# A decoder layer rewritten with the model dimension on the partitions: host-transposed x, stationary weights in 1 MB blocks, norms applied to products

## The chip, the core and the metric

One core of one Trainium2 chip runs one launch of the kernel. The metric is the device time of that launch in microseconds (us). The engines are named as in the profile: PE is TensorE (PEld its weight loads), DVE is VectorE, ACT is ScalarE, POOL is GpSimd, SP is SyncE, which issues nearly all transfers; PSUM is the memory that PE writes and SBUF the working memory.

## The reference, cut to what matters

The layer has 256 tokens of width 2048 in float32. Sixteen heads of three kinds (6 sliding-window, 4 block-sparse, 6 differential, written A, B, C below) share one table of relative-position biases. A mixture of 32 experts picks two experts for each token; a gated embedding and a final norm follow.

```python
def rms_norm(x, g):
    y = xf * lax.rsqrt(jnp.mean(xf * xf, axis=-1, keepdims=True) + EPS)
    return (y * g.astype(jnp.float32)).astype(x.dtype)
...
u = rms_norm(h, g_mix[i])
proj = u @ w_in[i]
...
# A: logits + bias, softmax with a sink;  B: causal blocks;  C: probs[0] - lam * probs[1], normed
h = h + jnp.concatenate([ya, yb, yc], axis=-1) @ w_out[i]
h = h + hier_moe(rms_norm(h, g_ffn[i]), w_group[i], w_expert[i], w1[i], w3[i], w2[i])
h = h + jax.nn.sigmoid(rms_norm(h, g_ple[i]) @ w_ple_gate[i]) * (p[i] @ w_ple_proj[i])
return rms_norm(h, g_final)
```

## The kernel before, in words

**Precision.** A float32 product is made of three faster ones: each weight block `W` and each activation `u` is cast to a rounded `whi`, `uhi` by ACT (line 645, 653) and the rest `wlo`, `ulo` is subtracted by DVE (line 838, 847). PE adds `whi·uhi + whi·ulo + wlo·uhi` in PSUM. One block of 1 MB (2048 float32 in each of 128 partitions) is thus one ACT cast, one DVE subtraction and 48 matmuls of 256 columns.

**Stages.** (1) SP loads x with the tokens on the partitions; its squares, the norm, and 32 transposes by PE give `uhi`, `ulo`. (2) 40 blocks of `w_in`, 128 output columns each, are projected one after the other (`project`, lines 1217 to 1219), weights stationary. Between blocks PE does the small steps of the heads: head a has its logits and softmax beside block START[a], its probabilities transposed one block later, and so on; START of the first head is 3. All matmuls of PE stand in one written order, and so do the instructions of each other engine; a wait holds everything behind it on that engine. (3) 16 half blocks of `w_out` (lines 1294 to 1296) with the tokens stationary. (4) Routing: the new h is normed and transposed, two small products and a chain of small DVE steps choose the experts; the products with `w_ple` (line 1343) stand between them. (5) A loop of 8 turns of four experts; each expert takes 12 blocks of 1 MB through a ring of 16 slots, 384 MB in all, each slot refilled by SP when PE has used it. (6) The tail: the result of the loop is normed and transposed again (`L1487`), 16 half blocks of the gate's weights follow (lines 1294 to 1296 again), then the sigmoid, two products and the add per 256 columns, their squares, the final norm, and 8 stores of 256 KB.

**The bias rows.** PE makes the 16 rows of the bias (384 values each) from the table; DVE copies them to SBUF; two stores by SP write each row 128 times into a DRAM buffer, 6 rows first, 10 rows then (line 494); POOL reads a head's 128 by 256 biases from there (line 584). SP's order is:

```python
store_rows(0, 0, SWA_HEADS)
for n in range(4, 6):
    fill_proj(n)
sp.wait_ge(bias_loaded[0], 16)
store_rows(1, SWA_HEADS, HEADS)
for n in range(6, N_PROJ):
    fill_proj(n)
```

The fills of blocks 6 and on stand behind both stores and behind the load of the first head's bias.

**The first gate block's rest** is made by POOL while DVE adds the loop's last results into h (line 615); DVE makes the other 15.

Of the kernel before, what the change touches and what calls it, by code (L numbers as in the profile page):

```python
# [20 lines left out]
F32 = mybir.dt.float32  # L35
# [17 lines left out]
EXPERTS = GROUPS * PER_GROUP  # L53
DE = 512
# [8 lines left out]
HEAD_RING = 8  # L63
# [12 lines left out]
C_END = C_POW + 4  # L76

# [16 lines left out]

# [67 lines left out]
HALF_READY = max(ORDER.index(a) for a in range(HEADS // 2)) + 1
assert ORDER[-1] >= HEADS // 2 and HALVES[2] == (0, 1)


D_PROJ = 0
D_OUT = D_PROJ + N_PROJ
D_PLE = D_OUT + N_OUT
D_GATE = D_PLE + N_OUT
NORM_FILLS = KT // 2  # L170


def layer(nc, A, out):

    with ExitStack() as ctx:
# [4 lines left out]

# [5 lines left out]
        RING_AT = base  # L186
        U_AT = RING_AT + HEAD_RING * SLOT * 4
# [3 lines left out]
        at = [H_AT + 16 * KB]  # L191
# [4 lines left out]
        def sb(name, shape, dt=F32):  # L196
# [9 lines left out]
        hp = place("hp", [P, TT, KT, P], U_AT)  # L206
        ring_u = place("ring_u", [P, 2 * SLOT], U_AT + 16 * KB)
        x_junk = place("x_junk", [P, TT, D], U_AT)
        ple_weights = ring_u[:, :].rearrange("p (g k n) -> p g k n", g=2, k=2)

        yhi = place("yhi", [P, HEADS, S], Y_AT, F32R)
        ylo = place("ylo", [P, HEADS, S], Y_AT + 16 * KB, F32R)
        ring_y = place("ring_y", [P, 4 * SLOT], Y_AT)


        ring_w = place("ring_w", [P, 2 * SLOT], W_AT)
        tokT = place("tokT", [P, KT, P], W_AT + 16 * KB)
        hT = place("hT", [P, 4, 2, S], W_AT + 16 * KB)
        ple0 = place("ple0", [P, D], W_AT + 24 * KB)
        gate_junk = place("gate_junk", [P, TT, D], W_AT)  # L220
        gate_sig = place("gate_sig", [P, 2, TT, 256], W_AT)

        whi = [[place(f"whi{p}{i}", [P, SLOT], o + 8 * KB * i, F32R) for i in range(HI_RING)]
               for p, o in enumerate((W_AT, Y_AT))]
        wlo = [place(f"wlo{i}", [P, SLOT], RING_AT + 8 * KB * i, F32R) for i in range(HEAD_RING)]
        h = place("h", [P, TT, D], H_AT)
# [7 lines left out]
        sq = sb("sq", [P, 4, TT, N_OUT])  # L234
        sumsq = sb("sumsq", [P, 4, TT])
        rstd = sb("rstd", [P, 4, TT])
        lam = sb("lam", [P, 4, HD // 2])
        small = sb("small", [P, 64])
        sinks = sb("sinks", [P, SWA_HEADS])
        nsinks = sb("nsinks", [P, SWA_HEADS])  # L240
        subg = sb("subg", [P, 2])
        work = sb("work", [P, 5632])
# [17 lines left out]
        qkv = {b: [work[:, 768 + 512 * i:1024 + 512 * i], work[:, 1024 + 512 * i:1280 + 512 * i]]  # L260
               for i, b in enumerate("qkv")}

        v_raw = work[:, 3712:3968]
        qkv["k"].append(work[:, 3968:4224])
        qkv["v"].append(work[:, 4224:4480])
        probs = work[:, 2304:3072].rearrange("p (m k) -> p m k", m=2)
        probsT = work[:, 3072:3456]
        head_out = work[:, 3456:3712].rearrange("p (t d) -> p t d", t=TT)
        choice = work[0:BUCKETS + 1, 3712:3712 + 2 * REL]
        rows_sb = work[:, 4480:4480 + 2 * REL]  # L270
        table = work[0:BUCKETS + 1, 5248:5248 + HEADS]
        diag = work[:, 5312:5312 + 2 * P].rearrange("p (t c) -> p t c", t=TT)
        junk = work[:, 5056:5312]
        wg_raw = work[:, 4480:4480 + KT * GROUPS]
        we_raw = work[:, 4544:4544 + KT * EXPERTS]
# [12 lines left out]
        rlT = work[0:GROUPS + EXPERTS, 0:S]  # L288
        rt = work[:, 1024:1024 + 16 * 64].rearrange("p (n t e) -> p n t e", n=16, t=TT)
        pT = work[:, 3072:3584].rearrange("p (k t) -> p k t", k=TT)  # L290
        p_tok = work[:, 2560:3072].rearrange("p (t c) -> p t c", t=TT)
        gl = rt[:, 0, :, 0:GROUPS]
        el, cand, one1, one2, masked = (rt[:, i, :, :] for i in (1, 2, 3, 4, 5))
# [17 lines left out]
        o4 = work[:, 0:2048]  # L311
        sel = work[:, 2048:2304].rearrange("p (t c) -> p t c", t=TT)
        selg = work[:, 2304:2560].rearrange("p (t c) -> p t c", t=TT)
        selgT = work[:, 2560:2816]
        esig, sig1, sig, hmul, hid, hidT = (work[:, 2816 + P * i:2944 + P * i] for i in range(6))
        ple = [ple0[:, :], work[:, 3584:5632]]

        g_fin = work[:, 0:2048]


        x_loaded = [sem(f"x_loaded{i}") for i in range(TT)]
        cst_loaded = sem("cst_loaded")
        table_masked = sem("table_masked")
        table_loaded = sem("table_loaded")
        small_loaded = sem("small_loaded")
        SMALL_LOADS = 8
        router_loaded = sem("router_loaded")
        slot_loaded = [sem(f"slot_loaded{i}") for i in range(RING)]
        ring_used = sem("ring_used")
        whi_ready = sem("whi_ready")  # L330
        wlo_ready = sem("wlo_ready")
        half_used = sem("half_used")
        g_mix_loaded = sem("g_mix_loaded")
        norm_ready = sem("norm_ready")
        norm_taken = [sem(f"norm_taken{i}") for i in range(2)]
        v_filled = sem("v_filled")
        v_ready = sem("v_ready")
        scaled = sem("scaled")
        rows_filled = sem("rows_filled")
        rows_copied = sem("rows_copied")  # L340
        rows_stored = [sem(f"rows_stored{i}") for i in range(2)]
        bias_loaded = [sem(f"bias_loaded{i}") for i in range(2)]
        chunk_squares = [sem(f"chunk_squares{i}") for i in range(4)]
        sumsq_ready = [sem(f"sumsq_ready{i}") for i in range(4)]
        mean_done = sem("mean_done")
        rstd_done = sem("rstd_done")
# [1173 lines left out]
```

## Time and profile before

| | us |
|---|---|
| median of 3 runs (1507.53 to 1510.22) | 1509.64 |
| span of the profiled execution, first to last instruction | 1506.8 |
| PE busy in it | 1118.4 (74%) |
| DVE, ACT, POOL busy | 455.5, 294.7, 26.2 |
| moved | 492.6 MB, mean 327 GB/s |

The chain of work that ended last is 49% PE and 42% transfers: the kernel is a row of stages, some limited by PE, one long one by transfers, some by neither. The median lies 2.8 us above the span of the profiled execution; a span compares with a span, and 2.8 us are added to compare with a run.

### The profile page before, as it was taken

To read this page: it belongs to the slowest core of one execution; us is meant where nothing else is said; L and a number is where in the kernel's file an instruction comes from. 1 tells how busy PE (TensorE), PEld (TensorE's weight loads), DVE (VectorE), ACT (ScalarE), POOL (GpSimd) and SP (SyncE) were. 2 spreads that over 40 slices of the span, in tenths; PEclk is the share of its full clock that TensorE was granted. 3 is DMA by queue.
4 is the path that set the end of the run, shared out by engine and by line. 5 is a ranking of instruction groups with operands and counts; after the bars stand their busy time and mean duration, and the time that the engine had idled before them with its cause. 6 is when DMAs were issued, how large, how long until landed. Compare 5 with 4: busy or idle time off the path is not lost.

```text
span 1506.8 us, 23398 instructions
## 1 busy us (share of the span) xinstructions
PE 1118.4 (74%) x9796; PEld 770.5 (51%) x9796; DVE 455.5 (30%) x812; ACT 294.7 (20%) x531; POOL 26.2 (2%) x47
## 2 busy tenths in 40 slices
PE   6439999999998668668558558557657756756997
PEld 6429999999976224224224224224223312422896
DVE  4117556545523121112013103103102112111663
ACT  5115444444311000000000000000000000001652
POOL 0000000000000000000000000000000000000100
PEclk9669999999999788788878968889888879978998
DMA  8479565557577999999999999999999999999831
GB/s 218 80 171 243 153 175 169 156 170 232 195 278 282 422 421 421 422 422 422 422 422 422 422 422 422 422 422 422 422 422 422 422 422 422 422 422 403 278 113 56
DMA packets 177870, 492.60 MB, mean 327 GB/s; under 512 B 9195, under 2 KB 125931, under 8 KB 128284
## 3 DMA queue, kind: packets, MB, share of 16 engines
q1 hardware_dynamic: 176716, 488.19, 84.9%
q0 software_dynamic: 1104, 3.70, 0.8%
q8 instruction: 37, 0.61, 0.2%
q14 instruction: 13, 0.11, 0.0%
HBM read 486.62 MB, written 5.24 MB: 326 GB/s over the span
## 4 chain that ended last, share of the span: by engine, by line
PE 49%; DMA 42%; DVE 3%; SPq 3%; issue 1%; ACT 1%; DVEq 0%; POOLq 0%; ACTq 0%; POOL 0%
DMA ring_y<-in_w 16%; DMA ring_w<-in_w 13%; DMA ring_a<-in_w 8%; PE bank L1431 7%; PE bank L1217 4%; PE bank L1218 4%; PE bank L1219 4%; PE bank L1294 4%; PE bank L1476 4%; PE bank L1296 4%; PE bank L1295 4%; PE bank L1466 4%; PE bank L1417 4%; DMA ring_a<-in_w_in 2%; DMA bias_rows<-work 2%; SPq L524 2%
## 5 line engine op out<-in xcount | busy, mean ns | idle before, releaser
L1431 PE MATMUL bank<-ring_a,tokT 128*32 128x256 f32 x2048 | 148.4, 442 | 84.0 <-DMA ring_a<-in_w 76.3
L1217 PE MATMUL bank<-uhi,whi 128*128 128x256 f32 x640 | 186.1, 291 | 0.0
L1218 PE MATMUL bank<-ulo,whi 128*128 128x256 f32 x640 | 182.5, 285 | 0.0
L1219 PE MATMUL bank<-uhi,wlo 128*128 128x256 f32 x640 | 182.5, 285 | 0.0
L838 DVE TENSOR_TENSOR wlo<-ring_a,whi 128x2048 fp32r<-128x2048 f32 x71 | 160.7, 2282 | 67.6 <-ACT whi L645 67.5
L645 ACT CAST whi<-ring_a 128x2048 fp32r<-128x2048 f32 x72 | 136.9, 1906 | 122.6 <-DMA ring_a<-in_w_in 70.6
L1431 PEld LDWEIGHTS bank<-ring_a,tokT 128*32 128x32 f32 x2048 | 76.9, 123 | 147.4 <-issue 122.2
L1111 DVE TENSOR_SCALAR work<-work 128x128 f32<-128x128 f32 x32 | 7.2, 224 | 410.1 <-ACT work L763 410.1
L763 ACT ACTIVATE work<-bank 128x128 f32<-128x128 f32 x32 | 8.9, 277 | 613.9 <-PE bank L1431 613.9
L1431 PE MATMUL bank<-ring_y,tokT 128*32 128x256 f32 x1024 | 82.2, 475 | 57.9 <-DMA ring_y<-in_w 57.9
L1217 PEld LDWEIGHTS bank<-uhi,whi 128*128 128x128 f32 x640 | 124.5, 195 | 0.1
L1218 PEld LDWEIGHTS bank<-ulo,whi 128*128 128x128 f32 x640 | 124.4, 194 | 0.1
L1219 PEld LDWEIGHTS bank<-uhi,wlo 128*128 128x128 f32 x640 | 124.2, 194 | 0.0
L1117 DVE COPY work<-bank 32x512 f32<-32x512 f32 x64 | 43.7, 683 | 204.7 <-PE bank L1466 203.7
L1466 PE MATMUL bank<-ring_a,work 128*32 128x512 f32 x512 | 86.7, 826 | 9.9 <-ACT work L765 6.3
L1431 PEld LDWEIGHTS bank<-ring_y,tokT 128*32 128x32 f32 x1024 | 42.3, 130 | 98.2 <-issue 88.8
L1417 PE MATMUL bank<-work,hp 128*128 128x128 f32 x512 | 67.5, 290 | 15.4 <-DVE work L1095 15.4
L1417 PEld LDWEIGHTS bank<-work,hp 128*128 128x128 f32 x512 | 62.7, 201 | 29.4 <-DVE work L1095 21.1
L1294 PE MATMUL bank<-whi,uhi 128*128 128x256 f32 x256 | 72.7, 284 | 0.7 <-DVE ulo L847 0.7
L1294 PE MATMUL bank<-whi,yhi 128*128 128x256 f32 x256 | 72.8, 285 | 0.0
L1296 PE MATMUL bank<-whi,ulo 128*128 128x256 f32 x256 | 72.4, 283 | 0.0
L1295 PE MATMUL bank<-wlo,uhi 128*128 128x256 f32 x256 | 72.4, 283 | 0.0
(199 smaller groups left out, 1420.9 us busy)
## 6 DMA issues: line engine op xcount, KB each, us to landing
ring_a<-in_w SPq DMA_DIRECT2D x192, 1024.0 KB, 26.5
ring_y<-in_w SPq DMA_DIRECT2D x96, 1024.0 KB, 26.5
ring_w<-in_w SPq DMA_DIRECT2D x48, 1024.0 KB, 27.4
ring_u<-in_w SPq DMA_DIRECT2D x48, 1024.0 KB, 25.9
ring_a<-in_w_in SPq DMA_DIRECT2D x40, 1024.0 KB, 6.3
ring_a<-in_w_out SPq DMA_DIRECT2D x16, 1024.0 KB, 5.4
ring_a<-in_w_ple_gate SPq DMA_DIRECT2D x16, 1024.0 KB, 10.3
h<-in_x SPq DMA_DIRECT2D x2, 1024.0 KB, 6.0
```

The lines of the kernel that those rows point to most:

```text
L645: nc.scalar.copy(hi_of(n)[:, :], slots(n % HEAD_RING)).then_inc(whi_ready, 1)
L838: V.tensor_tensor(wlo[n % HEAD_RING][:, :], slots(n % HEAD_RING), hi_of(n)[:, :].bitcast(F32), ALU.subtract).then_inc(wlo_ready, 1)
L1217: mm(o, hi[:, k, :], uhi[:, k, :], start=k == 0, stop=False)
L1218: mm(o, hi[:, k, :], ulo[:, k, :], start=False, stop=False)
L1219: last = mm(o, lo[:, k, :], uhi[:, k, :], start=False, stop=k == KT - 1)
L1294: mm(o, xhi[:, kk, ts], hi[:, k, :], start=first, stop=False, skip_group_check=True)
L1295: mm(o, xhi[:, kk, ts], lo[:, k, :], start=False, stop=False, skip_group_check=True)
L1296: last = mm(o, xlo[:, kk, ts], hi[:, k, :], start=False, stop=end, skip_group_check=True)
L1417: last = mm(bank[2 + i % 2][:, k * P:(k + 1) * P], hp[:, t, 4 * i + k, :], sel[:, t, :], start=t == 0, stop=t == TT - 1)
L1431: last = mm(bank[x % 2][SLOTS * j:SLOTS * (j + 1), 0:2 * P] .rearrange("p (m f) -> p m f", m=2), tokT[:, 4 * quarter + k, SLOTS * x:SLOTS ...
L1466: last = mm(bank[5 + x % 2][SLOTS * q:SLOTS * (q + 1), :], hidT[:, SLOTS * j:SLOTS * (j + 1)], w[:, q * 512:(q + 1) * 512], start=j == 0, ...
L1476: mm(bank[2 + i % 2][:, :], selgT[:, t * P:(t + 1) * P], o4[:, q * 512:(q + 1) * 512], start=True, stop=True).then_inc(scatter_filled, 1)
```

## The change

The host now lays out x, p and all weights but the experts' so that the model dimension lies on the partitions and each block is one piece of 8 KB in each partition; the result is transposed back on the host. h stays in that layout, so the 32 transposes ahead of the projections and of the gate fall away. `uhi`, `ulo` (and in the tail `ghi`, `glo`) are x times the gain, without the norm; the norm is applied to what comes out: to K by a row `rbc` spread over the partitions, to the logits by a factor `rs`, to V by ACT. Sums of squares are made by POOL, with a small product of PE (`token_sums`) over the partitions. All matmuls of the dense blocks keep their number, 48 of 256 columns per 1 MB, but weights are stationary everywhere: out and gate are 16 blocks of 128 columns. START of the first head is 4.

The bias rows are now stored once each (two small stores) and one transfer from DRAM to DRAM spreads them, 16 rows 128 times:

```diff
-            store_rows(0, 0, SWA_HEADS)
-            for n in range(4, 6):
-                fill_proj(n)
-            sp.wait_ge(bias_loaded[0], 16)
-            store_rows(1, SWA_HEADS, HEADS)
-            for n in range(6, N_PROJ):
-                fill_proj(n)
...
+            for n in range(3, 6):
+                fill_dense(n)
+            for i, (h0, h1) in enumerate(((0, SWA_HEADS), (SWA_HEADS, HEADS))):
                 sp.wait_ge(rows_copied, i + 1)
...
+                sp.dma_start(bias_row[h0:h1, :], rows_t[0:h1 - h0, i * REL:(i + 1) * REL]).then_inc(rows_stored[i], 16)
+            fill_dense(6)
+            for i in range(2):
+                sp.wait_ge(rows_stored[i], 16)
+            sp.dma_start(bias_rows, bias_row.unsqueeze(1).broadcast_to([HEADS, P, REL])).then_inc(rows_spread, 16)
+            fill_dense(7)
...
+            pool.wait_ge(rows_spread, 16)
             load_bias(0)
```

POOL squares x ahead of the start (four products of 1024 columns, then adds of 2048, 1024, 512 and 256), squares and adds h in the out blocks, and adds the squares that ACT makes of h in the tail (seven adds of 512 columns, then 15 of 256).

Routing takes its logits one piece of h at a time, two small matmuls inside the loop over the out blocks, three pieces behind:

```diff
+            for m in range(3, N_OUT):
+                pe.wait_ge(h_ready, m - 2)
+                pe.wait_ge(wlo_ready, N_PROJ + m)
+                out_heads(m, 0, HEADS, True)
+                route(m - 3)
+
+
+            for m in range(N_OUT - 3, N_OUT):
+                route(m)
+            for i in range(8):
...
+            token_sums(1, [acc])
```

The loop over the experts keeps its matmuls, its ring and its 384 MB; which slots are filled first, and the copies behind `w2` (`o4`, now with a stride), are changed.

In the tail DVE makes the rests of the first three gate blocks and `glo` in turn; PE takes these three blocks together, k by k, and then one block at a time. ACT and DVE have one loop over the 16 blocks:

```diff
+            for c in range(KT):
+                if c + HI_RING < KT:
+                    split_hi(N_HEAD + c + HI_RING, turns)
+                act.wait_ge(gate_taken, c + 1)
+                nc.scalar.activation(sig_t[:, c % 2, :], sig_t[:, c % 2, :], ACT.Sigmoid).then_inc(sig_ready, 1)
+                act.wait_ge(gated, c + 1)
...
+                nc.scalar.activation(sqg[:, c % 2, 0:S], h[:, c, :], ACT.Square).then_inc(o_squared, 1)
...
+            for c in range(KT):
+                if c + HI_RING < KT:
+                    split_lo(N_HEAD + c + HI_RING)
+                dve.wait_ge(gate_ready, c + 1)
+                sg = sig_t[:, c % 2, :]
+                V.tensor_tensor(sg, bank[GATE_BANK[c % 4]][:, 0:S], rbc[:, :], ALU.mult).then_inc(gate_taken, 1)
+                dve.wait_ge(sig_ready, c + 1)
+                link(V.tensor_tensor(sg, sg, ple[:, c, :], ALU.mult))
+                V.tensor_tensor(h[:, c, :], sg, h[:, c, :], ALU.add).then_inc(gated, 1)
```

Behind the last block stand `token_sums`, a spread of the last norm over the partitions, 16 DVE products of 256 columns and 4 stores of 512 KB.

**The start of SP's queue.** `ring_a` holds the weight blocks; `work`, `rows_t` and `bias_row` hold bias rows, `bias_rows` the 128 copies. Before:

```order
L457 DMA ring_a<-in_w_in 128x16x128 x2
L494 DMA bias_rows<-work 768x1x384
L457 DMA ring_a<-in_w_in 128x16x128 x2
L494 DMA bias_rows<-work 1280x1x384
L457 DMA ring_a<-in_w_in 128x16x128 x34
```

and now:

```order
L456 DMA ring_a<-in_w_in 128x2048 x3
L477 DMA bias_row<-rows_t 6x384
L477 DMA bias_row<-rows_t 10x384
L456 DMA ring_a<-in_w_in 128x2048
L481 DMA bias_rows<-bias_row 2048x1x384
L456 DMA ring_a<-in_w_in 128x2048 x33
```

The two stores of many copies from SBUF became two stores of single rows and one spread of all 2048 copies, with two more fills ahead of them.

**DVE behind the expert loop.** `wlo` are the rests of gate blocks, `ulo` and `glo` those of the activations. Before:

```order
L1123 TENSOR_TENSOR h<-bank,h 128x512
L1125 MEMSET small 128x1
L847 SCALAR_TENSOR_TENSOR ulo<-bank,gT_84,uhi 128x256 x8
L838 TENSOR_TENSOR wlo_73<-ring_a,whi_69 128x2048
L847 SCALAR_TENSOR_TENSOR ulo<-bank,gT_84,uhi 128x256 x8
L838 TENSOR_TENSOR wlo_74<-ring_a,whi_70 128x2048
```

and now:

```order
L1070 TENSOR_TENSOR h<-bank,h 128x512
L794 TENSOR_TENSOR wlo_52<-ring_a,whi_74 128x2048
L1078 SCALAR_TENSOR_TENSOR glo<-h,vec,ghi 128x256 x4
L794 TENSOR_TENSOR wlo_53<-ring_a,whi_75 128x2048
L1078 SCALAR_TENSOR_TENSOR glo<-h,vec,ghi 128x256 x4
L794 TENSOR_TENSOR wlo_54<-ring_a,whi_76 128x2048
```

The first block's rest, POOL's work before, stands on DVE behind the loop's last add, and three rests stand among the activations' parts.

**ACT in the gate blocks.** `whi` are casts of gate blocks, `gate_sig` and `sig_t` the sigmoids, the rows with `<-h` the squares. Before:

```order
L645 CAST whi_71<-ring_a 128x2048
L792 ACTIVATE gate_sig<-bank,rstd 128x256 x2
L638 ACTIVATE tokT,sq<-h 128x256 x2
L645 CAST whi_68<-ring_a 128x2048
L645 CAST whi_69<-ring_a 128x2048
L792 ACTIVATE gate_sig<-bank,rstd 128x256 x2
```

and now:

```order
L642 CAST whi_74<-ring_a 128x2048
L769 ACTIVATE sig_t<-sig_t 128x256
L775 ACTIVATE sqg<-h 128x256
L642 CAST whi_75<-ring_a 128x2048
L769 ACTIVATE sig_t<-sig_t 128x256
L775 ACTIVATE sqg<-h 128x256
```

Each cast now stands behind the square of the block four back, which waits for DVE's add of that block.

## Rows read from the trace of the kernel before

**Rows 1.** Stages: PE, PEld, DVE, ACT, POOL busy (count), clock, transfer share, GB/s

```profile
22.70:104.69 81.99, 34.55 (x258) 34.00 (x257) 19.06 (x29) 15.13 (x21) 2.52 (x5) 0.71 0.58 117
104.69:433.00 328.31, 328.31 (x2727) 324.81 (x2726) 178.34 (x288) 145.79 (x244) 14.55 (x29) 0.99 0.65 188
433.00:465.00 32.00, 29.92 (x161) 21.39 (x160) 14.14 (x58) 9.65 (x30) 0.90 (x2) 1.00 0.71 279
465.00:1388.30 923.30, 609.92 (x5768) 282.39 (x5772) 170.97 (x334) 53.16 (x126) 0.00 (x0) 0.83 1.01 420
1388.30:1506.80 118.50, 104.98 (x828) 98.38 (x820) 65.90 (x88) 58.35 (x91) 7.12 (x6) 0.96 0.49 158
```

**Rows 2.** Chain that ended last, start to 130 us: start, duration, what

```profile
21.76 34.64 DMA bias_rows<-work
56.69 5.78 DMA work<-bias_rows
62.49 0.81 SPq L494
63.35 36.73 DMA ring_a<-in_w_in
...
104.69 0.21 PE bank L1217
```

**Rows 3.** POOL in order of time: start, duration, what [idle before <-releaser]

```profile
97.11 0.54 POOL L584 DMA_DIRECT2D work<-bias_rows  x1 [39.67 <-DMA bias_rows<-work]
```

**Rows 4.** DMA issues: tile<-source, engine, count, KB each, us to landing

```profile
ring_a<-in_w_in SPq DMA_DIRECT2D x40, 1024.0 KB, 6.3
```

**Rows 5.** PE, a piece of the last out half block, 33 matmuls: start, duration, what

```profile
428.96 0.28 PE L1294 MATMUL bank<-whi,yhi 128*128 128x256 f32 x1
...
432.81 0.28 PE L1296 MATMUL bank<-whi,ylo 128*128 128x256 f32 x1
```

**Rows 6.** PE in the routing gap: start, duration, what

```profile
448.26 5.45 PE L1343 MATMUL bank<-ring_u,work 128*128 128x256 f32 x24
...
453.96 0.38 PE L1388 MATMUL bank<-work,cst 128*128 128x32 f32 x2 [0.25 <-DVE work L1042]
...
455.07 7.15 PE L1343 MATMUL bank<-ring_u,work 128*128 128x256 f32 x32
```

**Rows 7.** Groups of instructions, 1398 to 1507 us: count | busy us, mean ns | idle

```profile
L838 DVE TENSOR_TENSOR wlo<-ring_a,whi 128x2048 fp32r<-128x2048 f32 x15 | 34.0, 2286 | 5.2 <-ACT whi L645 5.2
L645 ACT CAST whi<-ring_a 128x2048 fp32r<-128x2048 f32 x14 | 26.5, 1906 | 19.3 <-PE bank L1296 17.0 <-POOL rstd L572 1.1 <-DMA ring_a<-in_w_ple_gate 1.1
L1141 DVE TENSOR_TENSOR h<-h,work 128x256 f32<-128x256 f32 x16 | 6.0, 418 | 0.3 <-ACT tokT L638 0.3
L792 ACT ACTIVATE gate_sig<-bank,rstd 128x256 f32<-128x256 f32 x14 | 5.8, 466 | 6.4 <-PE bank L1296 6.4
L638 ACT ACTIVATE tokT<-h 128x256 f32<-128x256 f32 x14 | 5.7, 410 | 10.9 <-DVE h L1156 10.9
L572 POOL TENSOR_TENSOR rstd<-sumsq,cst 128x2 f32<-128x2 f32 x2 | 1.5, 739 | 0.2
L1487 PE MATMUL bank<-cst,h 128*128 128x128 f32 x32 | 3.9, 274 | 0.8 <-DVE small L1125 0.8
```

**Rows 8.** The tail in order of time: DVE's adds, POOL, first and last steps

```profile
1392.60 4.55 POOL L615 TENSOR_TENSOR wlo<-ring_a,whi 128x2048 fp32r<-128x2048 f32 x1 [953.04 <-ACT whi L645]
1393.24 0.69 DVE L1123 TENSOR_TENSOR h<-bank,h 128x512 f32<-128x512 f32 x1 [0.36 <-PE bank L1476]
...
1397.91 0.69 DVE L1123 TENSOR_TENSOR h<-bank,h 128x512 f32<-128x512 f32 x1 [0.17 <-PE bank L1476]
1401.34 0.36 PE L1294 MATMUL bank<-whi,uhi 128*128 128x256 f32 x1 [0.69 <-DVE ulo L847]
1495.31 0.28 PE L1296 MATMUL bank<-whi,ulo 128*128 128x256 f32 x1
1499.53 4.49 SPq L560 DMA_DIRECT2D out_h<-h  x8
```

More of the change, by code:

```diff
@@ L76 @@
 C_END = C_POW + 4
+V_MIX, V_FFN, V_PLE, V_FIN = (i * KT for i in range(4))
+V_SINK = 4 * KT
+V_SUB = V_SINK + SWA_HEADS
+V_END = V_SUB + 1
 def constants():
@@ L219, in layer @@
[L219 to L226, printed above, removed]
+        ghi = place("ghi", [P, KT, S], Y_AT, F32R)
@@ L309, in layer @@
         iota_e = cst[:, C_IE:C_TH].rearrange("p (t g) -> p t g", t=TT)
[L311 to L321, printed above, removed]
+        sel = work[:, 0:256].rearrange("p (t c) -> p t c", t=TT)
@@ L500, in _ @@
[L500 to L511 removed]
+            fill_dense(2)
@@ new lines, in _ @@
+            power(1, sums_t[:, 1, :])
+            for i in range(KT // 2):
+                pool.wait_ge(g_squared, i + 1)
+                if i == 0:
+                    continue
+                if i >= 2:
+                    pool.wait_ge(accg_step, i - 1)
+                src = sqg[:, 0, :] if i == 1 else accg[:, :]
+                last = nc.gpsimd.tensor_tensor(accg[:, :], src, sqg[:, i % 2, :], ALU.add)
+                last.then_inc(accg_step if i < KT // 2 - 1 else acc_ready[2], 1)
+            power(2, sums_t[:, 2, :])
@@ new lines, in _, with mean, spread @@
+            split_lo(1)
+            def mean(n, row):
+                dve.wait_ge(sums_ready[n], 1)
+                V.tensor_scalar(row, bank[7 if n else 3][:, 0:TT], 1.0 / D, EPS, ALU.mult, ALU.add)\
+                    .then_inc(mean_ready, 1)
+            def spread(n, i):
+                dve.wait_ge(rstd_ready, n + 1)
+                for t in range(TT):
+                    last = V.tensor_scalar(diag[:, t, :], ident, rstd[:, n, t:t + 1], None, ALU.mult)
+                last.then_inc(diag_ready, 1)
+                dve.wait_ge(rbc_filled, i + 1)
+                return V.tensor_copy(rbc[:, :], bank[4 if n else 2][:, 0:S])
@@ L1177, in _ @@
+            mean(3, sums_t[:, 0, :])
+            link(spread(3, 2))
+            per = KT // OUT_PIECES
+            dve.wait_ge(o_squared, KT)
+            for i in range(OUT_PIECES):
+                for c in range(i * per, (i + 1) * per):
+                    last = V.scalar_tensor_tensor(h[:, c, :], h[:, c, :], g_fin[:, c:c + 1], rbc[:, :],
+                                                  ALU.mult, ALU.mult)
+                last.then_inc(out_ready, 1)
         @block.tensor
@@ new lines, in route @@
+            def route(m):
+                pe.wait_ge(h_ready, m + 1)
+                for t in range(TT):
+                    last = mm(bank[2][:, t * NR:(t + 1) * NR], h[:, m, t * P:(t + 1) * P], router[:, m, :],
+                              start=m == t == 0, stop=m == KT - 1, skip_group_check=True)
+                if m == KT - 1:
+                    last.then_inc(rl_ready, 1)
+            last_head = HEADS - 1
+            for j in range(N_PROJ):
+                if j == 3:
+                    spread_rstd(0, 0)
+                for a in range(last_head):
@@ new lines, in _, with ple_pair @@
+            token_sums(1, [acc])
+            def ple_pair(i):
+                if i >= 2:
+                    pe.wait_ge(ple_ready, i - 1)
+                for m in (2 * i, 2 * i + 1):
+                    for k in range(2):
+                        last = mm(bank[i % 2][:, (m % 2) * S:(m % 2 + 1) * S], w_ple[:, m, k, :], pT[:, k, :],
+                                  start=k == 0, stop=k == 1)
+                last.then_inc(ple_filled, 1)
+            pe.wait_ge(ple_loaded, 32)
+            for i in range(3):
+                ple_pair(i)
```

1208 lines of the change are left out of this document (568 added, 640 removed).

## The prediction, made before the changed kernel ran

> **What bounds the kernel now.** I read the stages first, then the chain from the start, then single rows of the gaps. In the stages the reader should see how unlike they are: from 104.69 to 433.0 us PE is busy all 328.3 us; from 465.0 to 1388.3 the transfers are (share 1.01, 420 GB/s), with DVE and ACT far from full; from 22.7 to 104.69 nothing is: PE 34.6 of 82.0, transfers 0.58 [rows 1]. So an edit pays only where its own stage waits for it.
>
> The chain says what the early stage waits for: a store of bias rows of 34.64 us from 21.76, the load of the first bias of 5.78, then at 62.49 the second store, behind which a fill of 1 MB takes 36.73; PE goes on with block 5 at 104.69 [rows 2]. POOL's next bias load stands until 97.11, so the second store too lasted from 62.49 to 97.1, 34.6 us [rows 3]. The first has 6 rows of 128 copies and the second 10, and they take equal time: the cost goes by the copies of a row, 34.64 / 128 = 0.27 us each of 1.5 KB, and not by bytes.
>
> **The start.** The 9.1 MB of x, six blocks and small arrays that SP now issues first take 21.7 us at 420 GB/s [rows 1]; from about 3 us that is 25. The two small stores (24 KB) stand behind them: 26.5. The spread is issued at about 28 after the next fill. Its time is not in the trace. From below, 3.15 MB at 420 GB/s is 7.5 us. From above, as many copies of a row as before at 0.27 us is 34.6. The reading side is DRAM now, and the nearest row for many short pieces from DRAM is the fill of `w_in`, 2048 runs of 512 B, 6.3 us to landing for 1 MB [rows 4]; three times that, for the spread's three MB, is 19. Between 7.5 and 19 I take 15, and 2 for the landing and for fills beside it: 45. The bias load takes 5.8 [rows 2]: 51. Some 3.5 us of small DVE and ACT steps of a softmax (seven of 0.4 to 0.5, the size of the 256-column rows in [rows 7]) end at 54.5, where PE takes block 5. PE needs 5.78 us for a block (33 matmuls start 0.120 us apart, 3.85 us over 32 steps [rows 5], times 48) and would be at block 5 near 46 (x's first piece lands near 5 us, the first block follows the four pieces of x until 18, four blocks 23, 5 for small steps), so it still waits some 8 us. **Gain: 104.7 − 54.5 = 50.2**; 58 if the spread takes 7.5, 31 if it takes 34.6.
>
> A price that only a page has: the Trainium skill, DMA: Bandwidth & Descriptors, section Latency and other measured facts, gives 207 to 214 GB/s for copies from HBM to HBM of tiles with rows of 16 KB; 3.15 MB would by it take 14.9 us (estimate), and the sum would be the same; no run here shows such a copy.
>
> **Projections and out blocks.** PE is the bound and its matmuls are the same, 48 per 1 MB. Added: 13 routing steps of two float32 products of 36 columns inside the loop. Five products of 32 columns stand between 453.96 and 455.07 [rows 6], 0.22 each; with their waits I take 0.52 a step, **+6.8**, and 1.2 for V and K taken late. **+8.** The norm moved to K, V and the logits is DVE and ACT work in a stage where they are busy 178 and 146 of 328 us [rows 1]: nothing on the path; if that cover went, 14 row products of 0.42 would be 6.
>
> **The routing gap** (433.0 to 465.0, 32.0 us, PE busy 29.9 [rows 1]). PE works through the products with `w_ple`, 24 and 32 records in 5.45 and 7.15 us [rows 6], which stay, 12.6 and, for all 64, about 14. Now: three last routings 1.5, 32 transposes of h 5 (as many are 3.9 us busy in [rows 7], with ACT's copies between), sums 0.5, `w_ple` 5.2 + 8.7, ranks 1.3, start of the loop 3.8: 26. Gone are the norm's chain and the router's transposes. **Gain 6.** The first expert cannot come much sooner than its DVE chain.
>
> **The expert loop** has the same 384 MB at 420 GB/s and stays at 923.3 [rows 1]: transfers bound it and the ring is full when it begins. The strided copies of `o4` are hidden but for the last turn, +0.7.
>
> **The tail.** Let D be the end of the loop's last add, 1398.6; before, PE begins 2.7 later at 1401.34 and ends its last matmul at 1495.6, 97.0 after D [rows 8].
> - The first rest was POOL's 4.55 us under DVE's adds [rows 8]; now DVE makes three rests of 2.29 [rows 7] and eight `glo` (0.42 each, as the two-input rows of [rows 7]) before all three blocks of the group can run: 6.9 + 3.3 = 10.2 after D, with six matmuls done. The other 138 take 16.6: 26.8.
> - Then PE stands for the norm: product, mean, POOL's power (0.74), spread, copy: 3.6. In the stage with PE's long gaps the granted clock was 0.71 of 2.4 GHz, against 0.99 in the next [rows 1], and behind its last gap a matmul took 0.21 us (the lower level, 1.2 GHz) against 0.120 later [rows 2, 5]; I put 2 us on the two restarts.
> - 13 blocks of 5.78: 75.1.
> - The loop of ACT and DVE is now in series: cast 1.91, rest 2.29, product 0.45, sigmoid 0.47, product 0.43, add 0.42, square 0.41 = 6.38, and some 0.2 of hand-overs: 6.6 a block against PE's 5.78. Before, casts ran up to four blocks ahead. PE has one block of lead; the loop falls behind by 0.82 in nine or so blocks: 7.7.
> Last matmul at D + 115, against 97: **+18**. What follows it was 11.3 (1495.6 to 1506.8). Now: product, sigmoid, product, add, square, POOL's add 3.5; sums, power, spread 3; 16 products of 0.42 are 6.7; the last store of 512 KB 3.3 (eight of 256 KB took 4.49 to issue and land in a row [rows 8]): 16.5. **+5.2.** With o4's 0.7 the tail costs 23.9.
>
> **Sum.** −50.2 + 8 − 6 + 23.9 = −24.3 against the span of 1506.8: 1482.5. The median of the runs is 2.8 above that span (0.2%), so 1485 as a run. About 0.2% is also what a measurement here can tell from no change.
>
> **Rivals.**
> (1) *POOL and DVE hold each other up.* POOL's new work, by L615's 4.55 us for 2048 columns [rows 8], is 17.6 us on x at the start (7936 columns), 8 for the first adds in the tail and 0.57 beside each block. If DVE stands while POOL reads SBUF, the bias rows come about 10 us later, the group's start 5 and each loop step 0.57 (12 of them, 7): 22 in all, 1507 as a run; half of it gives 1496. Against it: DVE's adds of 0.69 did not get longer beside POOL's 4.55 (0.69 at 1393.24, inside it, and at 1397.91, after it) [rows 8]; but those adds read one operand from PSUM, and no subtraction of two SBUF tiles ran beside POOL. The Trainium skill, SBUF — State Buffer, section Who interferes with whom, has this rule: a DVE instruction with two SBUF inputs and a GpSimd one that reads SBUF exclude each other for the whole instruction, and one with at most one SBUF input does not; the trace agrees in its second half. Chance 0.2.
> (2) *The spread is slow, and the kernel slower than before.* The place is the wait for `rows_spread`; the gain of 24.3 is gone when the spread takes 39 us, 0.31 us for each of the 128 copies of a row if they share out as before. That is hardly above the 0.27 measured, and reading and writing DRAM at once could cost it: at 0.53 it is 68, and the run 1538. Against it: the short runs of the fills from DRAM [rows 4]. Chance 0.1.
> (3) *The tail's loop is hidden and the spread fast.* If the spread takes 8 us and ACT's and DVE's hand-overs overlap so that PE keeps 5.78 a block, 7 + 7.7 more are gained: 1470. Chance 0.2.
> (4) *The start's gain is given back*: PE reaches the out blocks 40 us earlier but the fills don't keep up. The stage moves 188 GB/s of 420 [rows 1], so I give it 0.05, at 1509, no change.
>
> **How the numbers follow.** My forecast has 0.45, with 1477 to 1494 as its own range (the spread 8 to 25 us). The range reaches to rival 3 below and the full rival 1 above: 1467 to 1510, which leaves out the slow spread and what I have not seen. Faster: 0.45 + 0.2 + most of rival 1, 0.14 = 0.79; same: 0.04 of rival 1 and 0.04 of rival 4 = 0.08; slower: the rest, 0.13.
>
> **What would show it.** Right: one transfer into `bias_rows` of about 15 us from 28; block 5 of PE near 55; a PE stage of 336; 923 in the loop; the last add of the loop 115 us ahead of the last matmul, with steps of 6.6 in ACT's loop. Rival 1: DVE's subtractions of 2048 columns longer than 2.29, or idle, while POOL is busy. Rival 2: the transfer longer than 35. The forecast is wrong as a whole if DVE, in one written order, stands at a bias that is late and keeps a subtraction from PE, or if the loop is not bound by transfers any more.

## The result and the profile after

The changed kernel takes 1498.8 us (1497.8 to 1501.77), the kernel before 1509.7: ratio 0.9935, interval 0.9921 to 0.995. It is faster, by 10.9 us, less than half of the 24.7 forecast. That lies outside the forecast's own 1477 to 1494; only the whole range of 1467 to 1510, which reaches up to rival 1, holds it. The direction was right and the size was wrong.

The profiled execution of the changed kernel has a span of 1500.0, 1.2 above its runs' median, where that of before lay 2.8 below. It is the slowest of the four (1501.77 as a run). The accounts below are of spans: 6.8 us less where 24.3 were forecast, so 17.5 are to be found, of which by the medians some 3 are this execution's own (1498.8 against 1485 is 13.8).

The stages of the changed kernel, in the columns of [rows 1]:

```profile
15.80:64.40 48.60, 36.94 (x262) 34.93 (x262) 31.18 (x45) 14.98 (x18) 12.47 (x9) 1.00 0.80 294
64.40:406.00 341.60, 335.36 (x2781) 331.69 (x2779) 182.80 (x293) 139.08 (x217) 36.05 (x54) 0.99 0.51 182
406.00:430.80 24.80, 23.22 (x143) 20.48 (x144) 10.14 (x52) 9.18 (x18) 2.06 (x3) 1.00 0.53 212
430.80:1366.10 935.30, 611.34 (x5920) 308.89 (x5920) 215.56 (x345) 107.16 (x139) 0.26 (x1) 0.85 1.01 420
1366.10:1500.00 133.90, 102.52 (x788) 100.45 (x788) 78.41 (x105) 45.93 (x64) 26.11 (x24) 0.87 0.24 93
```

| | before | forecast | after | off by |
|---|---|---|---|---|
| PE takes block 5 | 104.3 | 54.5 | 64.4 | +9.9 |
| from there to the end of the out blocks | 328.6 | 336.3 | 341.3 | +5.0 |
| from there to the first expert | 32.1 | 26 | 25.1 | −0.9 |
| from there to the loop's last add | 933.6 | 934.3 | 935.3 | +1.0 |
| the tail | 108.2 | 131.4 | 133.9 | +2.5 |

**The start.** The changed kernel's DVE and POOL in order of time, with start, duration, what, and idle time before it:

```profile
8.38 4.95 DVE L800 SCALAR_TENSOR_TENSOR ulo<-h,vec,uhi 128x256 fp32r<-128x256 f32 x4 [7.48 <-ACT uhi L648]
13.24 2.38 DVE L805 TENSOR_TENSOR wlo<-ring_a,whi 128x512 fp32r<-128x512 f32 x1
15.54 9.53 DVE L800 SCALAR_TENSOR_TENSOR ulo<-h,vec,uhi 128x256 fp32r<-128x256 f32 x4
25.00 0.68 DVE L805 TENSOR_TENSOR wlo<-ring_a,whi 128x512 fp32r<-128x512 f32 x1
25.60 1.66 DVE L800 SCALAR_TENSOR_TENSOR ulo<-h,vec,uhi 128x256 fp32r<-128x256 f32 x4
```

```profile
5.34 1.89 POOL L554 TENSOR_TENSOR x_sq<-h 128x1024 f32<-128x1024 f32 x1 [4.91 <-DMA h<-in_xT]
8.86 6.22 POOL L554 TENSOR_TENSOR x_sq<-h 128x1024 f32<-128x1024 f32 x3 [1.62 <-DMA h<-in_xT]
15.15 8.78 POOL L559 TENSOR_TENSOR x_sq<-x_sq 128x2048 f32<-128x2048 f32 x3
24.01 0.78 POOL L559 TENSOR_TENSOR acc<-x_sq 128x256 f32<-128x256 f32 x1
...
53.66 1.26 POOL L573 DMA_DIRECT2D work<-bias_rows  x2 [9.97 <-DMA bias_rows<-bias_row]
```

A group of four DVE instructions takes 4.95 and 9.53 us while POOL squares and adds x, and 1.66 when it is done; a subtraction of 512 columns takes 2.38 and then 0.68. Taken one by one, the second group shows how: its four instructions end at 20.31, 22.81, 24.21 and 25.07, and POOL's four adds at 20.04, 22.52, 23.93 and 24.79. Each DVE instruction stands until one of POOL's adds is over and ends 0.3 us later. DVE lost 3.3 + 1.7 + 7.9 = 12.9 us, and PE, which began its first block at 15.77, waited 7.15 us in the middle of it. The bias rows are made behind that block, so they came late too: DVE copied them to SBUF at 33.74, and the spread was issued at 36.4 instead of 28. The spread itself, the forecast's least known term, took 16.9 us here and 15.4 to 17.2 in the experiments (15 was taken):

```profile
bias_rows<-bias_row SPq DMA_DIRECT2D x1, 3072.0 KB, 16.9
```

**A wait that the forecast did not have** stands at the first out blocks. ACT, DVE and PE of the changed kernel there:

```profile
316.36 5.50 ACT L642 CAST whi<-ring_a 128x2048 fp32r<-128x2048 f32 x3 [4.25 <-PE bank L1214]
```

```profile
318.29 4.49 DVE L794 TENSOR_TENSOR wlo<-ring_a,whi 128x2048 fp32r<-128x2048 f32 x2 [5.66 <-ACT whi L642]
322.70 1.08 DVE L921 TENSOR_TENSOR h<-bank,h 128x256 f32<-128x256 f32 x3
```

```profile
316.71 0.28 PE L1214 MATMUL bank<-yhi,wlo 128*128 128x256 f32 x1
323.22 0.55 PE L1212 MATMUL bank<-yhi,whi 128*128 128x256 f32 x1 [6.24 <-issue]
323.57 0.41 PE L1213 MATMUL bank<-ylo,whi 128*128 128x256 f32 x1
```

PE finishes the third out block and stands 6.24 us. The row names no releaser, but the code does: block 3 waits for the first add into h, since it takes that block's bank. On DVE the add is written behind two subtractions, whose casts wait on ACT for PE to finish the first out block, which ends together with the second and third. After the gap matmuls come 0.21 us apart, the lower level of the clock, where 0.12 is the pace at the higher one [rows 5].

**The tail.** DVE and POOL of the changed kernel behind the loop's last add, which ended at 1366.1:

```profile
1366.03 3.22 DVE L794 TENSOR_TENSOR wlo<-ring_a,whi 128x2048 fp32r<-128x2048 f32 x1
1369.18 3.67 DVE L1078 SCALAR_TENSOR_TENSOR glo<-h,vec,ghi 128x256 fp32r<-128x256 f32 x4
...
1374.98 3.69 DVE L1078 SCALAR_TENSOR_TENSOR glo<-h,vec,ghi 128x256 fp32r<-128x256 f32 x4
```

```profile
1365.84 1.26 POOL L618 TENSOR_TENSOR accg<-sqg 128x512 f32<-128x512 f32 x1 [951.85 <-ACT sqg L762]
1367.85 2.53 POOL L618 TENSOR_TENSOR accg<-accg,sqg 128x512 f32<-128x512 f32 x1 [0.74 <-ACT sqg L762]
```

Again four DVE instructions take 3.7 us where 1.66 is their own time, the subtraction 3.22 where 2.28 is, and POOL's adds of 512 columns are held too: 1.26 for the first, 2.53 for the second. DVE's rows follow each other without idle time, so it is these lengths that set the pace. The group of three gate blocks ran in full from 1380.92, 14.8 us after the add (10.2 forecast). The loop over the gate blocks behind it shows in the casts of ACT, one every 6.28 us:

```profile
1408.22 1.89 ACT L642 CAST whi<-ring_a 128x2048 fp32r<-128x2048 f32 x1
1412.81 0.42 ACT L769 ACTIVATE sig_t<-sig_t 128x256 f32<-128x256 f32 x1 [2.69 <-DVE sig_t L1092]
1414.17 0.42 ACT L775 ACTIVATE sqg<-h 128x256 f32<-128x256 f32 x1 [0.95 <-DVE h L1095]
1414.50 1.89 ACT L642 CAST whi<-ring_a 128x2048 fp32r<-128x2048 f32 x1
```

### The profile page after: what moved, and what is told of

Same layout as the page of the kernel before. It is cut to its first block, busy times and chain, and to the rows that moved or that the text cites. A ratio compares the mean times of both kernels' runs of the same rounds, so it can differ in the third digit from the quotient of the medians.

```text
span 1500.0 us, 23653 instructions
## 1 busy us (share of the span) xinstructions
PE 1109.4 (74%) x9886; PEld 796.5 (53%) x9886; DVE 525.6 (35%) x844; ACT 326.3 (22%) x474; POOL 85.8 (6%) x98
## 4 chain that ended last, share of the span: by engine, by line
PE 44%; DMA 38%; DVE 9%; issue 3%; SPq 3%; ACT 3%; DVEq 0%; POOL 0%; POOLq 0%; ACTq 0%
DMA ring_y<-in_w 26%; DMA ring_u<-in_w 10%; PE bank L1347 6%; PE bank L1132 5%; PE bank L1134 5%; PE bank L1133 5%; PE bank L1390 4%; PE bank L1334 4%; PE bank L1380 3%; SPq L494 3%; DVE wlo L794 2%; PE bank L1212 2%; PE bank L1213 2%; PE bank L1214 2%; DMA ring_a<-in_w 2%
## 5 line engine op out<-in xcount | busy, mean ns | idle before, releaser
L1347 PE MATMUL bank<-ring_a,tokT 128*32 128x256 f32 x2048 | 158.0, 464 | 116.7 <-DMA ring_a<-in_w 116.7
L1347 PEld LDWEIGHTS bank<-ring_a,tokT 128*32 128x32 f32 x2048 | 81.5, 129 | 194.6 <-issue 173.8
L1063 DVE COPY o<-bank 32x512 f32<-32x512 f32 x64 | 81.2, 1269 | 206.1 <-PE bank L1380 205.1
L745 ACT COPY o<-bank 32x512 f32<-32x512 f32 x64 | 81.3, 1270 | 182.0 <-PE bank L1380 181.3
L1347 PE MATMUL bank<-ring_u,tokT 128*32 128x256 f32 x1024 | 70.8, 423 | 41.9 <-DMA ring_u<-in_w 34.1
L1347 PE MATMUL bank<-ring_y,tokT 128*32 128x256 f32 x1024 | 71.4, 432 | 35.4 <-DMA ring_y<-in_w 35.4
L1380 PE MATMUL bank<-ring_a,work 128*32 128x512 f32 x512 | 80.8, 785 | 8.0 <-ACT work L742 6.3
L1399 PE MATMUL bank<-ghi,whi 128*128 128x256 f32 x256 | 75.6, 295 | 14.4 <-DVE wlo L794 8.2
L1390 PE MATMUL bank<-work,o 128*128 128x256 f32 x256 | 66.9, 417 | 21.6 <-DVE o L1063 21.6
L1212 PE MATMUL bank<-yhi,whi 128*128 128x256 f32 x256 | 75.1, 293 | 6.2 <-issue 6.2
L1334 PE MATMUL bank<-work,hp 128*128 128x128 f32 x512 | 66.6, 288 | 15.4 <-DVE work L1043 15.4
## 6 DMA issues: line engine op xcount, KB each, us to landing
bias_rows<-bias_row SPq DMA_DIRECT2D x1, 3072.0 KB, 16.9
```

The source lines that it names most:

```text
L745: nc.scalar.copy(o4[SLOTS * x:SLOTS * (x + 1), :, SLOTS * q:SLOTS * (q + 1)] .rearrange("p m c -> p c m"), bank[5 + x % 2][SLOTS * q:SLOTS ...
L1063: V.tensor_copy(o4[SLOTS * x:SLOTS * (x + 1), :, SLOTS * q:SLOTS * (q + 1)] .rearrange("p m c -> p c m"), bank[5 + x % 2][SLOTS * q:SLOTS ...
L1212: mm(o, hi[:, a, :], yhi[:, a, :], start=i == 0, stop=False, skip_group_check=True)
L1334: last = mm(bank[2 + i % 2][:, k * P:(k + 1) * P], hp[:, t, 4 * i + k, :], sel[:, t, :], start=t == 0, stop=t == TT - 1)
L1347: last = mm(bank[x % 2][SLOTS * j:SLOTS * (j + 1), 0:2 * P] .rearrange("p (m f) -> p m f", m=2), tokT[:, 4 * quarter + k, SLOTS * x:SLOTS ...
L1380: last = mm(bank[5 + x % 2][SLOTS * q:SLOTS * (q + 1), :], hidT[:, SLOTS * j:SLOTS * (j + 1)], w[:, q * 512:(q + 1) * 512], start=j == 0, ...
```

## The experiments

The theory: POOL's reads hold up DVE's instructions with two SBUF inputs, at the start and in the tail; and the out blocks' order costs a wait of its own. The rivals: DVE is slow for another reason (fills landing, ACT beside it), or the bias rows set the start whatever DVE does. Ratios are to the kernel before; the changed kernel's is 0.9935. The interval of such a ratio reaches some 2.5 us to either side, so the verdicts on single places rest on rows. The medians moved by less than the rows of the profiled executions say, as the changed kernel's profiled execution lies above its median; where other runs keep a place as it was, their rows are given to show the spread.

**Squares of x on ACT.** POOL keeps the adds.

```diff
-                nc.gpsimd.tensor_tensor(x_sq[:, k0:k1, :], h[:, k0:k1, :], h[:, k0:k1, :], ALU.mult)\
-                    .then_inc(x_squared, 1)
...
             split_hi(1)
+            for i in range(PIECES):
+                nc.scalar.activation(x_sq[:, i * 4:i * 4 + 4, :], h[:, i * 4:i * 4 + 4, :], ACT.Square)\
+                    .then_inc(x_squared, 1)
             split_hi(2)
```

> The squares of x are made by ACT (four of 1024 columns, behind its second cast) and POOL keeps only the four adds. Theory (POOL reading SBUF holds up DVE instructions with two SBUF inputs): DVE's groups of four activations' rests, 4.95, 9.53, 1.66, 1.66 us in the changed kernel, all take 1.66; PE's first block is not broken off for 7 us, block 5 of the projections starts near 54 instead of 64.4, and the run is some 10 us shorter, near 1489. Rival (the DVE is held by landing fills or by ACT beside it): the groups stay long and the time does not move. Between: POOL's adds now meet DVE's later subtractions and give half of it back, 1494.

Ratio 0.9924 (0.9908 to 0.9941), 1497.4 us. Block 1 began at 20.8 instead of 34.3, but block 5 at 62.5, where the changed kernel and three runs with the same start have 63.5 to 65.6. DVE, PE and POOL of this run:

```profile
8.21 1.67 DVE L798 SCALAR_TENSOR_TENSOR ulo<-h,vec,uhi 128x256 fp32r<-128x256 f32 x4 [7.31 <-ACT uhi L643]
...
10.40 1.67 DVE L798 SCALAR_TENSOR_TENSOR ulo<-h,vec,uhi 128x256 fp32r<-128x256 f32 x4
...
24.26 2.71 DVE L835 TENSOR_TENSOR small<-small 128x1 f32<-128x1 f32 x1 [2.01 <-ACT small L654]
...
27.20 10.33 DVE L792 TENSOR_TENSOR wlo<-ring_a,whi 128x2048 fp32r<-128x2048 f32 x3
```

```profile
35.53 0.98 PE L1140 MATMUL bank<-cst,acc 128*128 128x1 f32 x4 [8.67 <-POOL acc L554]
```

```profile
22.34 10.32 POOL L554 TENSOR_TENSOR x_sq<-x_sq 128x2048 f32<-128x2048 f32 x3 [21.90 <-ACT x_sq L650]
32.73 2.65 POOL L554 TENSOR_TENSOR acc<-x_sq 128x256 f32<-128x256 f32 x1
```

The activations' rests are at 1.67, with the same fills landing and ACT as busy beside them, so that part of the theory holds and its rival is out. But POOL's adds, moved later, now meet DVE's next work: a one-column subtraction, 0.16 in the changed kernel, takes 2.71 (it ends at 26.97, and POOL's first add at 26.96), three subtractions 10.33 instead of 6.70, POOL's own last add 2.65 instead of 0.78, and PE waits 8.67 for the sums. What was gained ahead of block 1 was nearly all lost before block 5. Even "half" was too much to expect.

**And the sums on DVE.** The squares stay on ACT, and one reduction by DVE takes the place of POOL's adds:

```diff
-                last = nc.gpsimd.tensor_tensor(dst, x_sq[:, 0:half, :], x_sq[:, half:2 * half, :], ALU.add)
...
+            dve.wait_ge(x_squared, PIECES)
+            V.tensor_reduce(acc[:, :], x_sq[:, :, :].rearrange("p k t -> p t k"), AX.X, ALU.add)\
+                .then_inc(acc_ready[0], 1)
```

> As with the squares of x on ACT, and the sum over the sixteen pieces is one DVE reduction (one input) instead of POOL's four adds, so POOL reads no SBUF in the first 30 us. Theory (POOL beside DVE cost the start some 10 us, first by the products, then by the adds that PE waits for): DVE's one-column product and its three subtractions are back at 0.16 and 6.9 us, PE does not wait 8.67 us for the sums, block 5 starts near 55 (64.4 in the changed kernel, 62.5 with POOL's adds left), run near 1490. Rival (the bias rows set block 5 whatever POOL does): block 5 stays above 60, run 1496 or more.

Ratio 0.9911 (0.9894 to 0.9927), 1495.6 us; block 5 at 59.7. The three subtractions took 6.70 again and the one-column subtraction 0.16. The rest of the way to 55 is the reduction itself:

```profile
22.28 7.35 DVE L817 TENSOR_REDUCE acc<-x_sq 128x256 f32<-128x4096 f32 x1 [0.59 <-ACT x_sq L641]
```

7.35 us, for which PE waited 2.95 and then 2.44 for the next block's rest. So the start is between the two expectations, in the direction of the theory, and the time is nearer to the rival's. The rival is out all the same: the bias rows did not set block 5 here, since DVE waited 8.34 us for PE's logits before it took up the bias.

**POOL writes only.** Its products and adds of x are fills with a constant; the kernel leaves out the first norm's sums.

```diff
+                nc.gpsimd.memset(x_sq[:, :, :], 1.0).then_inc(x_squared, 1)
...
+            nc.gpsimd.memset(acc[:, :], 1.0).then_inc(acc_ready[0], 1)
```

> The changed kernel with POOL's products and adds of x replaced by four fills with a constant of all 4096 columns and one of 256: POOL writes SBUF in the same stretch and reads none. It leaves out the first norm's sums. If what holds DVE up is POOL's reading, DVE's groups of four take 1.66 us beside a busy POOL; if any access of POOL does, they are as long as 5 to 9 us again.

One run of 1493.7 us, span 1491.9. POOL was busy from 5.18 to 19.6 and DVE did not notice:

```profile
5.18 14.43 POOL L555 MEMSET x_sq<- 128x4096 f32 x4 [4.74 <-DMA h<-in_xT]
```

```profile
8.24 1.67 DVE L793 SCALAR_TENSOR_TENSOR ulo<-h,vec,uhi 128x256 fp32r<-128x256 f32 x4 [7.34 <-ACT uhi L641]
...
15.04 1.67 DVE L793 SCALAR_TENSOR_TENSOR ulo<-h,vec,uhi 128x256 fp32r<-128x256 f32 x4
...
52.10 0.35 DVE L845 SCALAR_TENSOR_TENSOR att<-bank,rs,work 128x128 f32<-128x128 f32 x1 [15.56 <-DMA work<-bias_rows]
```

POOL busy with writing alone does not hold DVE; its products and adds, which read SBUF, do. The Trainium skill, SBUF — State Buffer, section Who interferes with whom, says that a DVE instruction with two SBUF inputs contends with a GpSimd one that reads SBUF and not with one that only writes it; the trace agrees (1.67 beside the fills, 4.95 and 9.53 beside the products and adds). The run shows the bound behind it as well: with the sums out of the way DVE waits for the bias until 52.10 and PE takes block 5 at 56.0, within 1.5 of the forecast's 54.5. The forecast's chain of bias rows was right for a start without POOL's reads and without anyone making the sums.

**The out blocks' adds first.**

```diff
+                if j == N_PROJ + 2:
+                    for m in range(3):
+                        add_out(m)
                 if j + 2 < N_HEAD:
                     split_lo(j + 2)
...
-                if j >= N_PROJ + 3:
-                    if j == N_PROJ + 3:
-                        add_out(0)
-                        add_out(1)
+                if j >= N_PROJ + 4:
                     add_out(j - N_PROJ - 1)
```

> DVE adds the first three out blocks into h ahead of the subtraction of the fifth block instead of behind that of the sixth. Theory (PE's 6.24 us at 317 us is a wait for the first add, which stands on DVE behind two subtractions that wait for casts that wait for PE): the idle time goes and so does the slow clock behind it, 8 to 9 us, run near 1490. Rival (PE would wait for the fifth block's weights instead, whose cast waits for the first out block's end): under 3 us, run 1496 to 1499.

Ratio 0.9899 (0.9883 to 0.9916), 1492.8 us. The gap is gone; from the first matmul of the out blocks to the last PE took 98.9 us instead of 107.7: 8.8, as expected. The other runs that keep the old order took 106.6 to 107.3 and those with the new one 98.9, so some 8 is the usual gain; the median moved by 6.0. DVE of this run:

```profile
315.39 1.14 DVE L921 TENSOR_TENSOR h<-bank,h 128x256 f32<-128x256 f32 x3 [3.67 <-PE bank L1214]
317.38 5.29 DVE L794 TENSOR_TENSOR wlo<-ring_a,whi 128x2048 fp32r<-128x2048 f32 x2 [0.85 <-ACT whi L642]
```

The two subtractions are no sooner for the out blocks' start, and 5.29 instead of 4.49 long beside POOL, which now squares h there; PE shows no wait for them.

**Start and out blocks together.** The edits of the DVE reduction and of the adds first.

> The start with POOL out of it and the out blocks' adds first, both together. If these two places are what the forecast had too short (10 and 9 us), the profiled span is the forecast's 1482 within 3 us and the run 1481 to 1485. If they share a cause or one hides the other, 1488 or more.

Ratio 0.9853 (0.9837 to 0.987), 1487.1 us, span 1486.3. The span is 4 over the forecast's 1482 where 3 were expected at most, and below the 1488 of the other expectation: block 5 came at 59.3 instead of 54.5, with the long reduction ahead of it, and that is 4.8. The two places are separate and add up; together they moved the changed kernel's time from 14 above the forecast's 1485 to 2 above it.

**Late sums in the tail.**

```diff
+                    pool.wait_ge(glo_ready, KT)
...
-                if i >= 2:
...
-                    act.wait_ge(accg_step, i - 1)
-                nc.scalar.activation(sqg[:, i % 2, :], h[:, 2 * i:2 * i + 2, :].rearrange("p k t -> p (k t)"),
+                nc.scalar.activation(sq8[:, i, :], h[:, 2 * i:2 * i + 2, :].rearrange("p k t -> p (k t)"),
```

> In the tail POOL adds the squares only when DVE has made all parts of the activations (the eight squares get buffers of their own, so ACT does not wait either). Theory (POOL's adds hold up DVE's rests): DVE's groups of four go from 3.7 to 1.66 us and the first subtraction from 3.22 to 2.29; PE's group of three blocks runs from 10 instead of 14.9 us after the loop's last add; run 4 to 5 us shorter, near 1494. Rival (the group waits for ACT's parts or casts): no change; or the sums come so late that PE waits for them behind the group: 0 to 2 us.

Ratio 0.992 (0.9904 to 0.9937), 1496.2 us; the tail took 128.5 us of 133.9. DVE of this run:

```profile
1363.84 2.28 DVE L793 TENSOR_TENSOR wlo<-ring_a,whi 128x2048 fp32r<-128x2048 f32 x1
1366.03 1.67 DVE L1077 SCALAR_TENSOR_TENSOR glo<-h,vec,ghi 128x256 fp32r<-128x256 f32 x4
```

Both are at their own times, and the group ran in full 9.8 us after the last add, against 10.2 forecast and 14.8 in the changed kernel. The edit also frees ACT of its waits for POOL, but DVE had no idle time there before, so these were not on the path. Five runs that keep the tail as it was took 132.3 to 133.8 for it.

**Casts one block further ahead.**

```diff
             split_hi(N_HEAD + GROUP3, turns)
+            split_hi(N_HEAD + HI_RING, turns)
             for c in range(KT):
-                if c + HI_RING < KT:
-                    split_hi(N_HEAD + c + HI_RING, turns)
+                if c + HI_RING + 1 < KT:
+                    split_hi(N_HEAD + c + HI_RING + 1, turns)
```

> In the loop over the gate blocks ACT's cast stands one block further ahead, in front of the sigmoid and square of the block, so that cast, subtraction, product, sigmoid, product, add and square are no longer one chain. Theory (the chain sets the 6.27 us of a block): PE's blocks come every 5.78 us, 11 times 0.49 less, run 5 us shorter, near 1494. Rival (DVE's own work or the hand-over between DVE and ACT sets the step): 6.2 to 6.3 us stay and the time does not move.

Ratio 0.992 (0.9903 to 0.9936), 1496.2 us; the tail took 127.7, and the last gate matmul came 4.7 earlier after the last add. ACT of this run, once PE's lead is used up:

```profile
1419.48 1.92 ACT L642 CAST whi<-ring_a 128x2048 fp32r<-128x2048 f32 x1 [0.68 <-PE bank L1402]
...
1425.24 1.91 ACT L642 CAST whi<-ring_a 128x2048 fp32r<-128x2048 f32 x1 [2.16 <-PE bank L1402]
```

Casts wait for PE, 5.76 us apart: PE sets the pace, as the theory has it.

Each of the two edits of the tail gave 2.6 us in the median, where 4 to 5 and 5 were expected.

**All four edits**: the start with the DVE reduction, the adds first, the late sums and the casts ahead.

> The start with POOL out of it, the out blocks' adds first, the late sums and the casts ahead in the tail. Their gains in the stages (9, 9, 5 and 6 us) add if each is in a stage of its own: span near 1471, run near 1470. If the tail's two overlap, 1474 to 1476.

Ratio 0.9796 (0.9779 to 0.9812), 1477.1 us, span 1474.9: 1 above the second expectation. Against the changed kernel's span, block 5 came 4.8 sooner, the out blocks gave 8.8, and the tail 9.5, where 5.4 and 6.2 had been measured singly: in the tail the gains overlap by 2. The remaining 2.0 are in the loop, inside its spread.

**A better version.** On top of these, the squares are added by DVE in four contiguous adds, POOL makes the first gate rest beside the loop's adds as it did before the change, and the norm's spread stands in the middle of the fourth gate block:

```diff
+            for half in (8, 4, 2):
+                link(V.tensor_tensor(x_sq[:, 0:half, :], x_sq[:, 0:half, :], x_sq[:, half:2 * half, :], ALU.add))
+            V.tensor_tensor(acc[:, :], x_sq[:, 0, :], x_sq[:, 1, :], ALU.add).then_inc(acc_ready[0], 1)
...
+            nc.gpsimd.tensor_tensor(lo_of(N_HEAD)[:, :], staging(N_HEAD), hi_of(N_HEAD)[:, :].bitcast(F32),
+                                    ALU.subtract).then_inc(wlo_ready, 1)
...
+                    if c == GROUP3 and k == 8:
+                        spread_rstd(2, 1)
```

> All four changes, and three more: at the start DVE adds the squares in four contiguous adds (about 4.4 us by its 2.29 for 2048 columns) instead of one strided reduction that took 7.35; POOL makes the first gate block's rest while DVE adds the loop's last results (one of their two inputs is in PSUM, so they should not be held: 0.69 us each); the norm's spread stands in the middle of the fourth gate block instead of ahead of it, so PE does not stop for it. By the stages 3, 2.3 and 3.4 us less than the run with all four, which took 1477: 1468 to 1470. Rival: POOL's subtraction reaches past the last add into DVE's first parts and gives its gain back, and PE stops at the fifth block for the norm instead: 1474.

Ratio 0.9759 (0.9746 to 0.9772), 1471.8 us: faster than both kernels, some 2 us above the expectation. Block 5 came at 57.0 and the tail took 120.7, against 59.6 and 124.4 with the four edits; the two additions in the tail were not run singly. DVE at the start, and DVE and POOL at the end of the loop:

```profile
22.15 4.28 DVE L821 TENSOR_TENSOR x_sq<-x_sq 128x2048 f32<-128x2048 f32 x3 [0.40 <-ACT x_sq L646]
26.47 0.42 DVE L822 TENSOR_TENSOR acc<-x_sq 128x256 f32<-128x256 f32 x1
...
1341.90 0.69 DVE L1066 TENSOR_TENSOR h<-bank,h 128x512 f32<-128x512 f32 x1 [0.17 <-PE bank L1389]
```

```profile
1341.75 4.55 POOL L598 TENSOR_TENSOR wlo<-ring_a,whi 128x2048 fp32r<-128x2048 f32 x1 [943.96 <-ACT whi L633]
```

DVE's adds of a PSUM and an SBUF input, five of which start within POOL's 4.55, stay at 0.69: neither holds the other.

## Why the forecast was off, step by step

- **The start, "Gain: 50.2".** This step failed. It gave DVE and POOL each its own time side by side; POOL's reads cost DVE 12.9 us and block 5 came at 64.4 instead of 54.5, so the gain was 39.9. The mechanism stood in the forecast as rival 1, with a chance of 0.2, and its size at the start, about 10, was right; the rows that spoke against it (an add of 0.69 beside POOL) had an input in PSUM, as the rival itself noted, and so were no evidence on instructions with two SBUF inputs. The chain of bias rows held without POOL: 56.0 when POOL only writes. PE's own way was put too short, at 46: in that run PE stood ready only from 50.7, and where DVE makes the sums it is this way, not the bias, that sets 59.7 and 57.0. The spread took 16.9 for 15. By the rate in the Trainium skill, DMA: Bandwidth & Descriptors, section Latency and other measured facts, the estimate was 14.9; the trace's 16.9 is 2 longer.
- **"PE is the bound and its matmuls are the same."** This failed as well, and no rival had it. The stage took 341.3 instead of 336.3. The routing steps cost 0.43 each, 5.6 for 13, less than the 6.8 taken; but the new order of the first three out blocks cost 8.8 in this execution, as the run with the adds first shows, and the rest of the stage took some 1.5 less than before, where 1.2 more was taken. The forecast had checked what is added to PE, not the round of waits PE, ACT, DVE, PE where three blocks end together.
- **The routing gap, "gain 6"**: 7. **The loop unchanged**: 935.3 against 933.6, and 933.4 to 936.8 in the experiments, so its 1.7 is hardly more than their spread; the strided copies of `o4` took 1.27 us each on DVE instead of 0.68, and the loop's time shows little of it.
- **The tail, "23.9"** with `o4`: 25.7 without it. POOL's adds held the group back by 4.6, which is rival 1 again; the 13 blocks behind the group took 78.2 for 82.8, with a step of 6.28 for 6.6. So the last matmul came 115.2 after the last add, where 115 was written: two misses of some 4.5 that cancel, which is luck. The end took 18.7 instead of 16.5.
- **Rival 1's total** of 1496 to 1507 holds the result of 1498.8, but not as it was told: the loss at the start was as large as rival 1 had it, the tail's loop steps were not touched (its adds and products of 0.42 to 0.43 stayed so until the last blocks), and the out blocks' wait, which no rival had, is in the sum. Rivals 2, 3 and 4 are out: the spread took 16.9, the loop in the tail was not hidden, and the start's gain was kept until the out blocks (40.8 us ahead at the first of them).

What stays open: the changed kernel's profile lies 1.2 above its median and others' 0.2 below to 4 below theirs, so a few us of each account by spans are that execution's own. The rows fit turns of whole instructions, in which the one that begins later stands until the other is over (with the late sums a subtraction of DVE from 1376.77 took its own 2.29, and POOL's add of 512 columns from 1376.99 took 3.22); no run was made to try this. Nor was it tried whether POOL's reading alone, without its arithmetic, holds DVE.

## What to carry to other kernels

Before work is moved to an idle POOL, list what DVE does in the same stretch: an instruction with two SBUF inputs and a POOL instruction that reads SBUF did not run side by side here, so POOL's time there is not free and must be added; beside instructions with an input in PSUM, or where POOL only writes, it cost nothing here. Where several blocks are made to end together, follow the loop of waits once round all engines, with each engine's written order, before PE's own work is taken as the bound. If one engine's cast, subtraction and last use of a block stand in one chain, issuing the cast one block earlier can be enough to let the matmuls set the pace, as it was here (5.76 us a block instead of 6.28).

## What the runs showed of the hardware

- A DVE instruction with two SBUF inputs that begins beside one of POOL that reads SBUF is held until that is over, whatever its own size: a one-column subtraction took 2.71 us beside POOL's add of 2048 columns and 0.16 alone.
- POOL is held too: its add of 512 columns took 2.53 against 1.26 in the tail, and its add of 256 columns 2.65 with the squares on ACT against 0.78 in the changed kernel.
- One strided DVE reduction of 4096 columns to 256 took 7.35 us, the same sum in four contiguous adds 4.28 + 0.42 = 4.7.
- Copying the 16 rows 128 times from DRAM to DRAM took 16.9 us (15.4 to 17.2 in the experiments); the stores from 6 and from 10 SBUF partitions took 34.6 each [rows 2, 3].
